# A Conformer convolution of two tiles moved to TensorE in four column groups

### What is the reference?

```python
h = rmsnorm(x, norm_mix)
a, g = split(h @ w_in + b_in)          # w_in: 1024 x 2048
u = a * sigmoid(g)
u = causal_dwconv(u, dw) + dw_b        # 31 taps, one filter per channel
x = x + silu(layernorm(u, ln_g, ln_b)) @ w_out + b_out
u = causal_dwconv(rmsnorm(x, norm_ffn) @ w_up, ff_dw) + ff_dw_b   # 3 taps
g, v = split(u)
x = x + (silu(g) * v) @ w_down
```

### Which lines change?

- TensorE convolves tiles 6 and 7 whole (`PE_TILES`); VectorE, ScalarE and GpSimd convolve the other six, 18 taps on VectorE and 13 products on ScalarE for each.
- For each of the two tiles, 16 matmuls with 32 columns of the identity (`spread_shifts`) lay the rows of 32 channels out four times, each time shifted by one position, on the 128 rows of PSUM; ScalarE copies that to `shifts`. Then 8 rounds of 4 matmuls (`convolve`) do four taps at once for 32 channels each; the four groups of 32 write four groups of rows of one bank.
- The first of these spreads stands in the middle of the last `w_in` tile; the sum for the shift stands after tile 4, no longer after tile 5.
- The second half of the first gate weights is loaded on the other queue, behind x. The first two sums of squares stand ahead of the first gate matmuls.
- `hT` is made from `xg`: one VectorE operation for four tiles, two GpSimd operations for the other four.
- `rest`, and two of the runs of `keep_busy`, are left out.

```diff
-PE_TILE, PE_TAPS = 6, 23
+PE_TILES = (6, 7)
+SHIFTS, GROUP = 4, 32
...
-    FIRST_TAPS = (18, 19, 18, 19, 18, 19, PE_TAPS, 20)
+    ROUNDS = -(-TAPS // SHIFTS)
+    GROUPS = P // GROUP
+    SPAN = TC + SHIFTS * (ROUNDS - 1)
+    FIRST_TAPS = (18, 18, 18, 18, 18, 18, TAPS, TAPS)
...
-    GLU_AT = {0: {16: 1}, 1: {15: 2}, 2: {13: 3}, 3: {11: 4}, 4: {8: 5}, 5: {6: 6}}
+    GLU_AT = {0: {16: 1}, 1: {15: 2}, 2: {11: 3}, 3: {7: 4}, 4: {4: 5}, 5: {3: 6, 11: 7}}
...
-    LOAD_COLS, LOADS, KEEP_WARM, KEEP_WARM_CONV, KEEP_WARM_IN = 512, 9, 13, 9, 4
-    PACED_IN, PACE = 3, 4
+    LOAD_COLS, LOADS, KEEP_WARM = 512, 9, 13
+    POOL_SCALED = (slice(4, 6), slice(6, 8))
...
-    SHIFT_TILES, SHIFT_AFTER = (0, 1, 2), 5
+    SHIFT_TILES, SHIFT_AFTER = (0, 1, 2), 4
...
@@ sync
+            sp.dma_start(big[:, 0, 0, HALVES[1]].rearrange("p k c -> p (k c)"), gate_in[1]).then_inc(gate0_loaded[1], 16)
             sp.dma_start(big[:, 0, 1].rearrange("p k c -> p (k c)"), value_in).then_inc(big_loaded[0], 16)
...
@@ gpsimd
+            for tiles in POOL_SCALED:
+                g.tensor_tensor(hT[:, tiles, :], xg[:, tiles, :], rstd[:, :].unsqueeze(1).broadcast_to([P, 2, W]),
+                                ALU.mult).then_inc(h1_pool_ready, 1)
...
@@ scalar
+            def copy_shifts(n):
+                a.wait_ge(spread_out, n + 1)
+                s.activation(shifts[:, n].rearrange("p (b g) t -> p b (g t)", b=2), ps[:, B_SPREAD:B_SPREAD + 2, 0:GROUPS // 2 * SPAN],
+                             ACT.Copy).then_inc(copied, 1)
...
@@ vector
-                for k in tiles:
-                    v.scalar_tensor_tensor(out=hT[:, k, :], in0=xT[:, k, :], scalar=col("norm_mix", k),
-                                           in1=rstd[:, :], op0=ALU.mult, op1=ALU.mult).then_inc(h1_ready, 1)
+                v.tensor_tensor(hT[:, tiles, :], xg[:, tiles, :], rstd[:, :].unsqueeze(1).broadcast_to([P, KT // 2, W]),
+                                ALU.mult).then_inc(h1_ready, 1)
...
@@ tensor
+            def spread_shifts(n):
+                c = PE_TILES[n]
...
+                pe.wait_ge(glu_ready, c + 1)
+                for g in range(GROUPS):
+                    for s in range(SHIFTS):
+                        to = slice(s * GROUP, (s + 1) * GROUP)
+                        b, first = B_SPREAD + g // 2, g % 2 * SPAN
+                        ins = mm(ps[to, b, first:first + SPAN], ident[:, g * GROUP:(g + 1) * GROUP], uT[:, c, s:s + SPAN],
+                                 start=True, stop=True, skip_group_check=True)
+                ins.then_inc(spread_out, 1)
+
+            def convolve(n, rounds):
...
+                for q in rounds:
+                    for g in range(GROUPS):
+                        to, m = slice(g * GROUP, (g + 1) * GROUP), (q * GROUPS + g) * GROUP
+                        ins = mm(ps[to, bank, 0:TC], diag[:, n, m:m + GROUP],
+                                 shifts[:, n, g, q * SHIFTS:q * SHIFTS + TC], start=False, stop=(q == ROUNDS - 1),
+                                 skip_group_check=True)
...
             for c in range(KT):
-                if c == 1:
-                    keep_busy(KEEP_WARM_IN)
                 for half, bank, signal in ((0, B_GATE, gate_done), (1, B_A, a_done)):
+                    if c == KT - 1 and half:
+                        spread_shifts(0)
...
-                        if 0 < c < PACED_IN and k % PACE == PACE - 1:
-                            rest(bank + c % 2, W)
...
-                    if c == PE_TILE:
-                        keep_busy(KEEP_WARM_CONV)
...
-            for j in range(PE_TAPS):
-                mm(ps[:, B_PECONV, 0:TC], diag[:, j, :], uT[:, PE_TILE, j:j + TC], start=(j == 0), stop=False)
...
+            convolve(0, range(ROUNDS // 2))
+            spread_shifts(1)
+            convolve(0, range(ROUNDS // 2, ROUNDS))
+            convolve(1, range(ROUNDS))
             stats()
```

More of the change, by code:

```diff
@@ L44, in conformer_ffn_core @@
     EARLY = at["dw"]
-    FIRST_TAPS = (18, 19, 18, 19, 18, 19, PE_TAPS, 20)
-    DVE_TILES = tuple(c for c in range(KT) if c != PE_TILE)
+    ROUNDS = -(-TAPS // SHIFTS)
+    GROUPS = P // GROUP
+    SPAN = TC + SHIFTS * (ROUNDS - 1)
+    assert SPAN + SHIFTS - 1 == W + 1
+    FIRST_TAPS = (18, 18, 18, 18, 18, 18, TAPS, TAPS)
+    DVE_TILES = tuple(c for c in range(KT) if c not in PE_TILES)
     POOL_SUMS = [0]
     for taps in FIRST_TAPS:
-        POOL_SUMS.append(POOL_SUMS[-1] + TAPS - taps - 1)
-    PRODUCTS_BEFORE = (0, 6, 19, 31, 44, 56, 69, 77)
-    SQUARES_AFTER = (83, 89)
-    GLU_AT = {0: {16: 1}, 1: {15: 2}, 2: {13: 3}, 3: {11: 4}, 4: {8: 5}, 5: {6: 6}}
+        POOL_SUMS.append(POOL_SUMS[-1] + max(TAPS - taps - 1, 0))
+    PRODUCTS_BEFORE = (0, 5, 15, 25, 35, 45, 55, 66)
+    SQUARES_AFTER = (62, 74)
+    SQUARED_LATE = (4, 5, 6, 7)
+    COPIES_AFTER = (70, 77)
+    GLU_AT = {0: {16: 1}, 1: {15: 2}, 2: {11: 3}, 3: {7: 4}, 4: {4: 5}, 5: {3: 6, 11: 7}}
     JOIN_AT, JOIN_POOL_AT = 1, 5
@@ L62, in conformer_ffn_core @@
     RMS1_AFTER = 3
-    LOAD_COLS, LOADS, KEEP_WARM, KEEP_WARM_CONV, KEEP_WARM_IN = 512, 9, 13, 9, 4
-    PACED_IN, PACE = 3, 4
-    SCALED_FIRST = 4
+    LOAD_COLS, LOADS, KEEP_WARM = 512, 9, 13
+    POOL_SCALED = (slice(4, 6), slice(6, 8))
     RESIDUALS_FIRST = 4
     SQUARES_FOLDED = {3: (1, 2, 3), 4: (4,), 5: (5,), 6: (6,)}
-    SHIFT_TILES, SHIFT_AFTER = (0, 1, 2), 5
-    SHIFT_PRODUCT = 66
-    SHIFTED_LATE, SHIFT_AT = 5, (5, 11)
+    SHIFT_TILES, SHIFT_AFTER = (0, 1, 2), 4
+    SHIFT_PRODUCT = 46
+    SHIFTED_LATE, SHIFT_AT = 4, (4, 11)
     STATS = (0, 1, 2, 3, 4, 5, 6, 7)
@@ L85, in conformer_ffn_core @@
     HALVES = (slice(0, KT // 2), slice(KT // 2, KT))
-    B_GATE, B_A, B_STAT, B_PECONV = 0, 2, 7, 0
+    B_GATE, B_A, B_STAT, B_PECONV = 0, 2, 7, (0, 2)
+    B_SPREAD = 6
     B_IDLE = 5
@@ L108, in conformer_ffn_core @@
         hT = sb("hT", [P, KT, W])
-        uT = sb("uT", [P, KT, W])
+        uT = sb("uT", [P, KT, W + 1])
         vT = sb("vT", [P, KT, TC])
@@ L118, in conformer_ffn_core @@
         pool_sum = sb("pool_sum", [P, 2, TC])
-        pe_part = sb("pe_part", [P, TC])
+        shifts = sb("shifts", [P, len(PE_TILES), GROUPS, SPAN])
         neg_shift = sb("neg_shift", [P, TC])
@@ L125, in conformer_ffn_core @@
         ident = sb("ident", [P, P])
-        counts = sb("counts", [P, LOAD_COLS], mybir.dt.int32)
         spread = sb("spread", [P, LOAD_COLS], F32R)
-        zeros = sb("zeros", [P, W])
         eps = sb("eps", [P, 1])
         unread = sb("unread", [P, 1])
-        diag = sb("diag", [P, PE_TAPS, P])
+        diag = sb("diag", [P, len(PE_TILES), ROUNDS * GROUPS * GROUP])
+        counts = diag[:, 0, 0:LOAD_COLS].bitcast(mybir.dt.int32)
         big = sb("big", [P, BIG, 2, KT, P])
@@ L157, in conformer_ffn_core @@
         small_loaded = [sem(f"small_loaded{n}") for n in range(SMALL)]
-        zeros_ready = sem("zeros_ready")
         ones_ready, ident_zero, ident_ready = sem("ones_ready"), sem("ident_zero"), sem("ident_ready")
-        diag_loaded = sem("diag_loaded")
+        diag_loaded = [sem(f"diag_loaded{n}") for n in range(len(PE_TILES))]
         counts_ready, spread_ready = sem("counts_ready"), sem("spread_ready")
         x_squared = sem("x_squared")
-        x_folded, rms1_summed, std1_ready, rstd1_ready, h1_ready = (
-            sem("x_folded"), sem("rms1_summed"), sem("std1_ready"), sem("rstd1_ready"), sem("h1_ready"))
+        x_folded, rms1_summed, std1_ready, rstd1_ready, h1_ready, h1_pool_ready = (
+            sem("x_folded"), sem("rms1_summed"), sem("std1_ready"), sem("rstd1_ready"), sem("h1_ready"),
+            sem("h1_pool_ready"))
         xg_ready, first_scaled = sem("xg_ready"), sem("first_scaled")
@@ L171, in conformer_ffn_core @@
             sem("pe_conv_out"))
-        shift_summed, shift_ready, shifted, part_shifted, v_squared, off_ready, squares_ready = (
-            sem("shift_summed"), sem("shift_ready"), sem("shifted"), sem("part_shifted"), sem("v_squared"),
-            sem("off_ready"), sem("squares_ready"))
+        shift_summed, shift_ready, shifted, v_squared, off_ready, squares_ready, edge_ready, spread_out, copied = (
+            sem("shift_summed"), sem("shift_ready"), sem("shifted"), sem("v_squared"),
+            sem("off_ready"), sem("squares_ready"), sem("edge_ready"), sem("spread_out"), sem("copied"))
         off_squared, centred, var_ready, std_ready, rstd_ready, scaled, z_ready = (
@@ L193, in conv_slot @@
             return ps[:, B_CONV[n % 2], e * 256:e * 256 + TC]
-        shifted_ready, squared = {PE_TILE: (pe_conv_out, 1)}, {}
+        shifted_ready = {c: (pe_conv_out, n + 1) for n, c in enumerate(PE_TILES)}
         for n, c in enumerate(DVE_TILES):
             shifted_ready[c] = (shifted, 1) if c < SHIFTED_LATE else (dve_conv, n + 1)
-        for c in range(KT):
-            squared[c] = max(c - SHIFTED_LATE + 2, 1)
+        squared = {c: 1 for c in range(SHIFTED_LATE)}
+        for n, c in enumerate(SQUARED_LATE):
+            squared[c] = n + 2
```

(108 more changed lines are left out.)

### Where does the old version spend its time?

How to read it: one execution, slowest core, us unless ns; L and a number is a source line. 1 busy time by engine, 2 the same in 40 slices (tenths; PEclk the granted TensorE clock), 3 DMA queues, 4 the chain that set the end, 5 groups by cost and what they waited for, 6 DMA issues and landing times.

```text
span 191.9 us, 3900 instructions; the slowest of 8 cores (190.0 to 191.9 us)
## 1 busy us (share of the span) xinstructions
PE 184.8 (96%) x1375; PEld 176.0 (92%) x1375; DVE 109.1 (57%) x347; ACT 109.2 (57%) x273; POOL 89.5 (47%) x119
## 2 busy tenths in 40 slices
PE   5799999999999999999999999999999999999993
PEld 4599999999998999999999999999999999999991
DVE  2329999999996734596555444443333344444441
ACT  3435878899696954455664444444444444444431
POOL 3002798899881000044466644444444444444440
PEclk9999999999999999999999999999999999999999
DMA  5999999999999999999999999999999800000002
GB/s 139 271 319 336 347 333 346 321 348 339 334 357 326 342 323 301 333 331 331 330 350 339 340 348 329 347 335 321 328 323 323 289 7 0 3 0 0 3 0 109
DMA packets 9955, 50.37 MB, mean 263 GB/s; under 512 B 1232, under 2 KB 1360, under 8 KB 6096
## 3 DMA queue, kind: packets, MB, share of 16 engines
q1 hardware_dynamic: 9360, 49.31, 77.1%
q10 hardware_dynamic: 576, 0.82, 1.7%
HBM read 49.60 MB, written 0.52 MB: 261 GB/s over the span
## 4 chain that ended last, share of the span: by engine, by line
PE 96%; issue 1%; DVE 1%; ACT 0%; POOL 0%; POOLq 0%
PE ps L734 41%; PE ps L644 19%; PE ps L746 16%; PE ps L688 8%; PE ps L605 5%; PE ps L678 3%; PE ps L609 1%; PE ps L668 1%; PE ps L624 1%; PE ps L666 1%; PE ps L620 1%; DVE spread L421 0%; PE ps L653 0%; ACT out_sb L412 0%; POOL counts L245 0%
## 5 line engine op out<-in xcount | busy, mean ns | idle before, releaser
L283 POOL TENSOR_TENSOR wd_lo<-small,wd_hi 128x1024 fp32r<-128x1024 f32 x22 | 52.1, 2367 | 74.4 <-ACT wd_hi L390 49.7
L734 PEld LDWEIGHTS ps<-hT,big 128*128 128x128 f32 x672 | 78.0, 191 | 1.5
L734 PE MATMUL ps<-hT,big 128*128 128x130 f32 x672 | 78.2, 275 | 0.0
L337 ACT ACTIVATE prods<-uT,cols 128x130 f32<-128x130 f32 x94 | 29.5, 389 | 5.8 <-DVE uT L452 5.8
L644 PE MATMUL ps<-hT,big 128*128 128x160 f32 x224 | 32.1, 299 | 0.0
L644 PEld LDWEIGHTS ps<-hT,big 128*128 128x128 f32 x224 | 31.0, 190 | 0.1
L512 DVE SCALAR_TENSOR_TENSOR ps<-uT,cols,ps 128x130 f32<-128x130 f32 x110 | 30.3, 346 | 0.0
L265 POOL TENSOR_TENSOR pool_acc<-pool_acc,prods 128x130 f32<-128x130 f32 x62 | 24.9, 434 | 1.5 <-ACT prods L337 1.3
L390 ACT ACTIVATE wd_hi<-small 128x1024 fp32r<-128x1024 f32 x22 | 22.9, 1041 | 0.0
L581 DVE SCALAR_TENSOR_TENSOR y_g<-ps,cols,y_g 128x128 f32<-128x128 f32 x21 | 7.4, 351 | 27.1 <-ACT y_g L402 27.1
L402 ACT ACTIVATE y_v<-ps,cols 128x128 f32<-128x128 f32 x21 | 9.6, 456 | 22.3 <-PE ps L734 22.3
(11 more groups left out here) (98 smaller groups left out, 195.7 us busy)
## 6 DMA issues: line engine op xcount, KB each, us to landing
big<-in_w_up SPq DMA_DIRECT2D x22, 1024.0 KB, 10.0
small<-in_w_down SPq DMA_DIRECT2D x22, 512.0 KB, 9.8
big<-in_w_in SPq DMA_DIRECT2D x7, 1024.0 KB, 19.0
small<-in_w_out SPq DMA_DIRECT2D x8, 512.0 KB, 29.1
diag<-in_diag SPq DMA_DIRECT2D x1, 1472.0 KB, 30.2
xT<-in_x SPq DMA_DIRECT2D x2, 320.0 KB, 4.8
big<-in_gate ACTq DMA_DIRECT2D x2, 256.0 KB, 7.9
big<-in_value SPq DMA_DIRECT2D x1, 512.0 KB, 8.7
```

What stands on the lines that cost most here:

```text
L283: g.tensor_tensor(wd_lo[:, p % WD, :], small[:, p % SMALL, :], wd_hi[:, p % WD, :].bitcast(F32), ALU.subtract).then_inc(wd_lo_ready, 1)
L337: s.activation(prods[:, number % RING, :], uT[:, c, j:j + TC], ACT.Copy, scale=tap_col(c, j)).then_inc(product_ready, 1)
L734: ins = mm(ps[:, (2 * p + half) % UP_BANKS, 0:TC], big[:, p % BIG, half, k, :], h2, start=(k == 0), stop=(k == KT - 1))
```

### How fast was the old version?

| What | Value |
|---|---|
| Time, median of 3 runs | 195.91 us (195.7 to 196.31) |
| Profiled execution: its own time, its span | 193.94 us, 191.9 us |
| TensorE busy, share of the span | 184.8 us, 96% |
| VectorE / ScalarE / GpSimd busy | 109.1 / 109.2 / 89.5 us |
| Chain that ended last: `w_in` (L644), old taps (L678), `w_out` (L688) | 19%, 3%, 8% |
| The same: FFN up (L734), FFN down (L746), unread matmuls (L605) | 41%, 16%, 5% |
| HBM read | 49.60 MB |

### What was expected?

TensorE, busy 96% of the span, was taken as the bound, with VectorE equally full ahead of the FFN. About 9 us free on VectorE, some 4 given back by TensorE: 5 us earlier, 191.0 us, range 187.0 to 197.0.

### What happened to the run time?

The edit cost 11.3% of the run time.

The changed kernel took 217.79 us (median of 4 runs, 217.29 to 221.91) against 195.81 us before: ratio 1.1135, interval 1.109 to 1.118, slower by 11%.

What follows compares the result with a forecast made beforehand.

Steps and rivals of the forecast that it cites:

- the FFN behind the change takes its 111 us whenever it starts: FFN, 78 to 189 us: its 111 us stay fixed, so the change is worth only how much earlier it starts.
- The likeliest gain: Whole kernel: the FFN starts 5 us earlier, giving 191.0 us; chance of faster 0.79.
- `w_out`, and with it the FFN, starts earlier by what VectorE saves: Ahead of the FFN: about 9 us come free on VectorE, TensorE gives back some 4, so 5 us earlier.
- VectorE was to get about 8 us shorter: VectorE before the layer norm: taps from 131 to 108, about 6.2 us; scalings of h merged into one operation, 1.7 us less.
- The start was to bring 1 to 3 us: Kernel start: new load order and earlier sum of squares fill part of TensorE's waiting and slow passes, 1 to 3 us.
- The zero and filler matmuls were to be saved on TensorE: TensorE ahead of the FFN: zero and filler matmuls of 2.17, 0.93 and 2.09 us go.
- The 64 and 32 matmuls in column groups were to take some 11 us: TensorE, nearly all behind w_in: 23 us one after another, 6 if four groups run at once; some 11 us assumed.
- The rival on which the slower outcome was placed: Column groups run one after another, the tail grows 17 us where 8 are saved: 205 us; chance of slower 0.16.
- TensorE's longer tail: TensorE behind w_in: the added column-group matmuls set the end there and give back some 4 us of VectorE's saving.

### Why was the prediction wrong?

The prediction was 191.0 us (187 to 197), 5 us faster; measured were 217.79 us, 22 us slower.

**The main cause was not in it.** The change moves the sum for the shift, for which TensorE needs the first three convolved tiles, from behind tile 5 of `w_in` to behind tile 4. There TensorE arrives before VectorE has convolved them, and stands still for 1.7 us; this is called the first wait below. Some 5 to 11 us after it had set in again at full, the granted clock of a pair of cores fell from 1.0 to 0.81 and stayed there for some 160 us, until about 200 to 205 us; the slowest core so needed 215 us where cores that kept the clock needed 190.5 to 192.1. Filling this one wait with seven matmuls that nobody reads took the kernel from 217.8 to 194.3 us, six matmuls of zeros did as well (193.7 us), and the same sum moved up in the kernel before made seven of eleven executions take 217 to 219 us. The wait raises the chance of the fall and doesn't force it: in the profiled execution it is as long on all eight cores and two fell, in others up to six; three of 48 executions of the kernel before lost the clock without it. The first suspect was another part of the change, the eight matmuls of zeros in `w_in` that it leaves out. They have no part: put back into the changed kernel they left it at 219.2 us, and taken out of the kernel before they left it at 195.0 us.

The step that failed is the first, that the FFN behind the change takes its 111 us whenever it starts. It held as long as the clock did. At 0.81 one tile of it takes 5.84 us in place of 4.95, and the whole FFN on the slow core 127.6 us in place of 109.0. The prediction counted TensorE's time in busy microseconds; a wait of TensorE behind tile 4, and a clock that could fall, are nowhere in its sum.

**The likeliest gain failed too.** With the first wait filled and the clock at 1.0 the ratio to the kernel before is 0.9998: no 5 us. There `w_out` starts at 62.1 to 63.6 us on the eight cores, before at 61.2 to 63.4. The step that failed here is that `w_out`, and with it the FFN, starts earlier by what VectorE saves: TensorE sets that start now. Point by point:

- VectorE was to get about 8 us shorter, by taps and scalings: in work it did, though its scaling took 1.42 us and not 0.8. But on core 0 it idles 3.5 us between its first tap and its last sum, before 0.2, so that it is done only 3.8 us earlier (53.96 us, before 57.80). Then it idles 7.47 us ahead of the layer norm, before 1.25 us: the time comes free behind the last tap, where now TensorE's own convolution is awaited.
- The start was to bring 1 to 3 us: right. The first tap of VectorE begins at 14.0 to 15.7 us, before at 15.7 to 17.9 us, 0.6 to 3.4 us earlier by core; on core 0, with the 0.6, TensorE waits 1.5 us for gate weights.
- The zero and filler matmuls were to be saved on TensorE: they are gone, but TensorE then waits for VectorE in the middle of `w_in`. What it needs there is the product of tile 6, and VectorE has that no earlier: 31.3 us behind its first tap (47.03 less 15.69), before 30.3 us (46.55 less 16.29), on core 0. It waits 1.07 us for the negative shift and 0.88 us for GpSimd's sum, and the operation that adds the shift (0.69 us) now comes ahead of this product; that is more than the five taps saved ahead of it, 1.35 us at 0.27.
- The 64 and 32 matmuls in column groups were to take some 11 us, 6 if four groups run at once: on core 0 they take 6.4 us in all, 4.03 us for the 64 of 130 columns, 63 ns each where one took 223 ns before, and 2.35 us for the 32 of 158, 73 ns each. The Trainium skill, "TensorEngine Tiling (Array Packing)", section "Tiling Modes", says that different tiles of the array can load weights and multiply in parallel; the trace agrees, by the 63 ns. The rival on which the slower outcome was placed, groups one after another at 205 us, is refuted: the outcome was slower by another way.
- TensorE's longer tail was to give back 4 us: it isn't longer. From the end of `w_in` to the start of `w_out` core 0 takes 13.0 us (51.20 to 64.18), before 13.3 us (48.52 to 61.80). The fast column groups replace the old taps and the 2.09 us of fillers. In these 13.0 us TensorE stands still for 1.2 us ahead of the last 16 instructions in column groups. What for isn't shown: the profile names no releaser, ScalarE's copy had been done at 54.30 us, 3 us before, and in the kernel with zeros in the first wait there is no such gap. The 2.4 us by which `w_out` starts later on this core come from `w_in`, where the first spread and half a tile, 3.7 us, stand behind the product of tile 6, where before only 1.6 us of `w_in` were left when it was ready.

On the fall itself: the Trainium skill, "TensorE: Matmul & The Clock Gate", section "Seeing it yourself", describes a peak-current limiter that takes TensorE of a whole die to 13/16 of its clock, and holds it for as long as the load lasts. The 0.81 agrees with that figure. The rest does not agree with what was measured here. Eight cores at work kept 0.998 to 1.0 through the profiled execution of the kernel before. Pairs of cores fell, mostly without the other pair of their die. Core 2 came back to 1.0 at 205 us with its FFN still running at full; the cores that kept their clock take 190.5 to 192.1 us and were probably done by then, but in the kernel with the zero matmuls put back the low stretch began and ended earlier (41 to 200 us) and was as long.

What stays open: how a wait of TensorE brings the clock down, and why the first one does it and not the second, 1.3 to 1.6 us in front of matmuls in column groups; with the second left and the first filled, none of ten executions fell. What decides which pair falls is open too: in the changed kernel 2 and 3 each time and 0 and 1 never, with the zero matmuls put back also 0 and 1. So is why the clock comes back after some 160 us. Whether the sum put back behind tile 5 would do without fillers was not tried.

### What carries over to other kernels?

Before a span is explained by its lines, read the span and the granted clock of every core: two slow cores with another clock are another question than eight slow ones. On a kernel that keeps TensorE full on all cores, a wait of under 2 us in the middle can cost more than its length (here 1.7 us cost 23 on the cores that fell), and filling it with matmuls that nobody reads, zeros included, is cheap insurance: none of the 29 executions with the first wait filled lost the clock. And when an engine is relieved, ask where its time comes free: only what it delivers earlier to the one that waits for it counts.

### What was not expected of the hardware?

- A granted clock of 0.81 on pairs of cores, for some 160 us (44.4 to about 205 us, in another kernel about 41 to 200) after one standstill of 1.7 us. In the kernel before with the wait, and with nothing else of the change but the zero matmuls gone, pairs were at 0.86 on average in seven of eleven executions.
- Zeros by zeros keep the clock as well as data do: 193.7 and 194.3 us.
- fp32 matmuls with 32 columns of weights, in four column groups in turn, follow each other 3.5 times as fast as full ones (63 against 223 ns for 130 columns). A change back to full width costs little: in the chain of core 0, two full-width instructions of 130 columns right behind column groups take 0.42 us, elsewhere 0.22.
